# Attention's branch between the last two gate slices, and the mixed state rounded on ScalarE

## What was changed

In `recurrence_part` ScalarE takes gate halves 7 to 9 ahead of both splits of slices 6 and 7 (before: halves 8 and 9 between them). Slice 6 now uses the place of slice 4 again, and slice 7 has the third place for itself. In `mix_part` TensorE multiplies attention's branch between slice 6 and slice 7, and ScalarE splits weight piece 1 before it takes the last two gate halves. VectorE adds the branches once, in place; ScalarE rounds the sum to the high part, and VectorE subtracts for the low part one pair of chunks later. The first term of the output products waits for the rounding, the second for the low part. The load of expert chunk 2 waits for the end of all gate slices, since the third place overlaps it.

```diff
@@ recurrence_part, ScalarE
-            take_gates(act, m, 7, 8)
+            take_gates(act, m, 7, 10)
             split_gate(act, m, WHOLE + 2)
-            take_gates(act, m, 8, 10)
             split_gate(act, m, WHOLE + 3)
             take_gates(act, m, 10, 12)
@@ mix_part, SyncE
             if i == RING + 1:
+                sp.wait_ge(m.gate_done, 2 * GATES)
                 load_expert_chunk(sp, m, a, 2)
-                sp.wait_ge(m.gate_done, 2 * GATES)
                 load_expert_chunk(sp, m, a, TOP)
@@ mix_part, TensorE
         gate_in_parts(pe, m, WHOLE + 2)
-        gate_in_parts(pe, m, WHOLE + 3)
         for j in range(4):
             branch("att", j, 0, 2 * j * P, 0)
+        gate_in_parts(pe, m, WHOLE + 3)
...
-                       (lambda p, k: pe.wait_ge(gated, k // 2 + 1)) if i == 0 else None)
+                       (lambda p, k: pe.wait_ge(gated if p == 1 else rounded, k // 2 + 1)) if i == 0 else None)
@@ mix_part, ScalarE
+        def round_mixed(j):
+            act.wait_ge(summed, j + 1)
+            act.activation(mixed_hi[:, 2 * j:2 * j + 2, :], mixed[:, 2 * j:2 * j + 2, :], ACT.Copy).then_inc(rounded, 1)
+
         split(0)
-        take_gates(act, m, 12, 16)
+        take_gates(act, m, 12, 14)
         split(1)
+        take_gates(act, m, 14, 16)
         act.preload_act_table_set("natural_log_exp_and_others")
         split(2)
+        round_mixed(0)
         split(3)
+        for j in range(1, 4):
+            round_mixed(j)
@@ mix_part, VectorE
         split_low(0)
-        split_low(1)
...
+        def rest_of_mixed(j):
+            dve.wait_ge(rounded, j + 1)
+            x, hi, lo = (y[:, 2 * j:2 * j + 2, :] for y in (mixed, mixed_hi, mixed_lo))
+            dve.tensor_tensor(lo, x, hi.bitcast(F32), ALU.subtract).then_inc(gated, 1)
+
+        split_low(1)
         for j in range(4):
             gate("att", j, 0, mixed[:, 2 * j:2 * j + 2, :])
         split_low(2)
         for j in range(4):
             x = mixed[:, 2 * j:2 * j + 2, :]
-            hi, lo = (y[:, 2 * j:2 * j + 2, :] for y in (mixed_hi, mixed_lo))
             gate("rwkv", j, 1, part[:, :, :])
             dve.drain()
-            dve.tensor_tensor(hi, x, part[:, :, :], ALU.add)
             dve.tensor_tensor(x, x, part[:, :, :], ALU.add)
-            dve.drain()
-            dve.tensor_tensor(lo, x, hi.bitcast(F32), ALU.subtract).then_inc(gated, 1)
-            if j == 1:
+            dve.drain().then_inc(summed, 1)
+            if j == 2:
                 split_low(3)
+            if j > 0:
+                rest_of_mixed(j - 1)
+        rest_of_mixed(3)
         split_low(4)
@@ program
-            m.gate_pairs = (first, second, third, first)
+            m.gate_pairs = (first, second, first, third)
```

More of the change, by code:

```diff
@@ L1531, in mix_part @@
     filled, drained = m.filled, m.drained
+    summed, rounded = sem("branches_summed"), sem("mixed_rounded")
     gated, squared, folded, x_done = sem("gated"), sem("m_squared"), sem("squares_folded"), sem("x_done")
```

## The program it belongs to

```python
p = h @ w_in
q, k, v, p_rwkv, p_gate = jnp.split(p, [...], axis=-1)
...
y_att = att.reshape(B, S, ATT_OUT_WIDTH).astype(x.dtype) @ w_att_out
y_rwkv = rwkv7_time_mix(p_rwkv, ...)          # ends with o @ w_rwkv_out
gates = jax.nn.sigmoid(p_gate.astype(jnp.float32)).astype(x.dtype)
mixed = gates[..., :D] * y_att + gates[..., D:] * y_rwkv
x = x + mixed @ w_out
x = x + hierarchical_moe(rms_norm(x, norm2_gain), ...)
```

## Where the time went without the edit

| | before |
|---|---|
| time, median of 3 runs | 1388.93 us (1387.55 to 1391.21) |
| profiled execution | 1387.61 us, its span 1385.7 us |
| TensorE matmul busy | 1184.9 us (86%) |
| VectorE busy | 744.1 us (54%) |
| ScalarE busy | 490.4 us (35%) |
| mean bandwidth of the DMA queues | 252 GB/s |
| mean granted TensorE clock | 0.937 of full speed |

### Its profile

The page is one execution under the profiler, slowest core; times in us unless marked ns, Lnnn a source line. Parts: engine busy times, 40 slices in busy tenths (PEclk is TensorE's granted clock), DMA queues, the critical chain, the costliest instruction groups (busy, mean ns, idle before and its releaser), DMA issues.

```text
span 1385.7 us, 22574 instructions
## 1 busy us (share of the span) xinstructions
PE 1184.9 (86%) x9519; PEld 945.5 (68%) x9519; DVE 744.1 (54%) x1148; ACT 490.4 (35%) x674; POOL 2.9 (0%) x12
## 2 busy tenths in 40 slices
PE   7999999999475674736656999999999999999998
PEld 6988798995131221312122898899998998899997
DVE  5484855665010110101001899887777899877776
ACT  4542433422000000000000655744446565744444
POOL 0000000000000000000000000000000000000000
PEclk9999999999886778868788999999999999999999
DMA  8841204898999999999999835576665435676650
GB/s 263 283 138 34 90 4 153 278 398 316 426 428 426 425 426 428 427 426 426 426 426 395 291 122 150 161 219 185 183 182 183 146 115 161 188 204 190 186 153 31
DMA packets 180985, 349.50 MB, mean 252 GB/s; under 512 B 8140, under 2 KB 154737, under 8 KB 167954
## 3 DMA queue, kind: packets, MB, share of 16 engines
q1 hardware_dynamic: 180394, 347.40, 69.3%
q10 hardware_dynamic: 488, 0.62, 0.2%
HBM read 346.93 MB, written 3.43 MB: 253 GB/s over the span
## 4 chain that ended last, share of the span: by engine, by line
PE 59%; DMA 17%; DVE 2%; issue 2%; SPq 1%; ACT 1%; DVEq 1%; ACTq 0%
PE ps L2710 25%; PE ps L2746 12%; DMA expert_ring<-in_w_expert_up 7%; PE ps L1910 6%; DMA expert_top<-in_w_expert_up 4%; PE ps L1941 3%; DMA expert_early<-in_w_expert_up 2%; DMA expert_ring<-in_w_expert_gate 2%; PE ps L1595 2%; PE ps L1898 2%; PE ps L1955 2%; PE ps L2722 2%; PE ps L2684 2%; DMA expert_ring<-in_w_expert_down 1%; SPq L2045 1%
## 5 line engine op out<-in xcount | busy, mean ns | idle before, releaser
L1910 PE MATMUL ps<-expert_ring,w_slot 128*32 128x512 f32 x640 | 117.0, 722 | 99.7 <-DMA expert_ring<-in_w_expert_gate 47.0
L3058 DVE TENSOR_TENSOR w_lo<-expert_early,w_hi 128x2048 fp32r<-128x2048 f32 x80 | 182.8, 2291 | 26.1 <-ACT w_hi L2852 22.8
L1983 DVE TENSOR_TENSOR hT<-ps,hT 128x512 f32<-128x512 f32 x8 | 8.5, 1065 | 346.6 <-PE ps L1910 346.6
L2852 ACT ACTIVATE w_hi<-expert_early 128x2048 fp32r<-128x2048 f32 x80 | 153.0, 1919 | 56.4 <-PE ps L2746 33.8
L1910 PEld LDWEIGHTS ps<-expert_ring,w_slot 128*32 128x32 f32 x640 | 30.3, 129 | 164.5 <-issue 164.5
L2710 PE MATMUL ps<-x_hi,w_hi 128*128 128x256 f32 x960 | 134.2, 282 | 0.0
L2710 PE MATMUL ps<-x_hi,w_lo 128*128 128x256 f32 x960 | 134.1, 282 | 0.0
L2710 PE MATMUL ps<-x_lo,w_hi 128*128 128x256 f32 x960 | 132.3, 280 | 0.0
L2710 PEld LDWEIGHTS ps<-x_hi,w_hi 128*128 128x128 f32 x960 | 122.9, 188 | 3.8 <-issue 1.6
L2710 PEld LDWEIGHTS ps<-x_hi,w_lo 128*128 128x128 f32 x960 | 123.0, 190 | 0.0
L2710 PEld LDWEIGHTS ps<-x_lo,w_hi 128*128 128x128 f32 x960 | 121.0, 188 | 0.0
(11 more groups left out here) (516 smaller groups left out, 2149.8 us busy)
## 6 DMA issues: line engine op xcount, KB each, us to landing
expert_ring<-in_w_expert_gate SPq DMA_DIRECT2D x22, 2048.0 KB, 29.2
expert_ring<-in_w_expert_up SPq DMA_DIRECT2D x18, 2048.0 KB, 30.6
expert_early<-in_ffn_up SPq DMA_DIRECT2D x36, 1024.0 KB, 6.1
expert_ring<-in_w_expert_down SPq DMA_DIRECT2D x14, 2048.0 KB, 29.7
w_slot<-in_w_in SPq DMA_DIRECT2D x27, 1024.0 KB, 5.5
expert_early<-in_w_in SPq DMA_DIRECT2D x20, 1024.0 KB, 6.0
expert_early<-in_ffn_down SPq DMA_DIRECT2D x18, 1024.0 KB, 5.0
expert_early<-in_w_expert_gate SPq DMA_DIRECT2D x6, 2048.0 KB, 26.5
```

The costliest lines, as they stand in the source:

```text
L1910: mm = pe.matmul(m.ps[rows_of(e), b, :], x_quad[:, k, rows_of(e)], w[e][:, k, :], start=(k == 0), stop=(k == KC - 1))
L2852: act.activation(w_hi[:, half_slot(l, i), :], raw_slot(m, i), ACT.Copy).then_inc(S["w_hi"], 1)
L3058: dve.tensor_tensor(w_lo[:, s, :], raw_slot(m, i), w_hi[:, s, :].bitcast(F32), ALU.subtract).then_inc(S["w_lo"], 1)
```

## Timing with the edit

The edit hardly moved the run time (+0.31%).

The kernel with the change took 1392.01 us (median of 10 runs, 1389.67 to 1393.61), the kernel before 1387.97 us (10 runs, 1385.17 to 1391.21). The ratio is 1.0031, with a 95% interval of 1.0021 to 1.0041: about 4.3 us slower by the ratio (the medians lie 4.0 us apart). The profiled execution took 1393.61 us, the longest of the ten, with a span of 1391.8 us, so its trace shows the loss at its largest.

The account below looks back on a forecast made before the run. TensorE was taken to set the end between 247 and 290 us, stopping for VectorE's third low half: +2.6 us later, less 0.7 us of matmuls already done, about +1.9 us. Forecast 1390.6 us, within 1387.0 to 1394.0.

Parts of the forecast that it names:

- same: Whole kernel: the outcome of no clear change in time, given chance 0.80, against faster 0.07 and slower 0.13.
- The block's end: End of the recurrence's block: both splits come after slice 4's last half, so the next block begins at about 255.5, not 254.39 us.
- VectorE's third low half: Before the output projection: the low half of the third chunk pair, which TensorE awaits, comes at 289.4 against 286.8 us.
- The row of sigmoid, table load, ScalarE's copy and VectorE's rest: After the last gate slice: 0.39, 1.28, 1.92 and 2.29 us follow in a row, ending at 279.2 instead of 276.3 us.
- way to a closed stop: Before the output projection: if the table load and the later split are hidden, TensorE's stop closes, giving 1387 us.
- count of eleven operations: VectorE before the third low half: eleven operations of 0.69 us, mostly 0.61 apart, drains and a split, about 10.2 us, before 10.6.
- The four operations removed from VectorE: VectorE in the mixing stage: their removal only shortens a chain that begins later.
- way to a clear slowdown: Expert stage: later weight pieces and expert chunks make each hand-over slip by more, 1394.5 us; slower had chance 0.13.
- what follows hands a shift on one for one: After the stop before the output projection: routing, the experts' transfers and the second layer pass on any shift unchanged.
- the sum of +2.6 and -0.7 us: At the stop before the output projection: later third low half, less six more matmuls done by TensorE, about +1.9 us.

## Review

### Why the prediction was right in its path and short by the clock

The forecast was 1390.6 us (its sum, +1.9 us, gives 1390.8), with 0.80 on "same"; measured were 1392.01 us and a ratio of 1.0031 (1.0021 to 1.0041), +4.3 us: small, but slower. The main cause of the outcome is twofold. When TensorE was kept busy with unused matmuls through its stops, the granted clock stayed at 1.00 there in the trace, and the changed kernel was only 1.7 us slower than before (ratio 1.0012, 1.0003 to 1.0020); that is the later path that was forecast. The other 2.6 us or so were matmuls at half the granted clock behind the stops, and the forecast had no term for them. That the time still lay within the stated 1387.0 to 1394.0 us is owed to the width of that range, and in part to luck: the three runs of before from which the forecast started had a median of 1388.93 us, ten had 1387.97.

- The block's end, forecast 1.1 us later: right. Both splits of the last gate slices wait for slice 4, SyncE's last load waits for them, and the block began 8.06 us behind gate half 9 (the last half of slice 4) instead of 6.95. The forecast named only the stop of 2.19 us before the output products; TensorE also stood at the block's end, and that stop grew from 1.40 to 2.51 us. With nothing changed but ScalarE's order there and the places of the slices, the kernel was 3.1 us slower (ratio 1.0022, 1.0013 to 1.0030); in its trace 2.56 us were lost before the expert gather, 1.1 by the later start and 1.45 by a half clock some 32 us later.
- VectorE's third low half (the low part of the mixed state's third pair of chunks, for which TensorE stops), forecast 2.6 us later: right at full clock. With the stops filled it came 42.2 us behind gate half 9; before it was 39.4 us.
- The row of sigmoid, table load, ScalarE's copy and VectorE's rest (the high and the low part of weight piece 2), forecast as what decides VectorE's start: right in its times (the rest ended at 280.2 us, forecast 279.2, and 1.5 us of half clock lie ahead of it), but not as the bound. The forecast's way to a closed stop was 1387 us if the table load and the later split were hidden. With the copy put ahead of the last gate halves VectorE started 4.2 us earlier, and the third low half still came with a 1.70 us stop of TensorE, since VectorE then waited for the recurrence's banks and had the same chain in front; the kernel was still 2.6 us slower than before (ratio 1.0019).
- What then held the third low half was the order on VectorE, which the forecast had in its count of eleven operations but did not single out: the low halves came one pair later, so that the last pair's gating and sum stood ahead of it. Making the third low half right behind the second took about 2.9 us off the changed kernel (ratio to before 1.0010 instead of 1.0031); in the trace it ended 1.3 us earlier and one of TensorE's two stops was gone. That the rest of the 2.9 us is clock was not shown.
- The four operations removed from VectorE, forecast to bring nothing on the path: right. The rounding on ScalarE alone, with all else as before, left the time at a ratio of 1.0000 (0.9989 to 1.0010): 12 operations ahead of the third low half became 11, and waits for the banks and for ScalarE took more than the one saved (11.2 us instead of 10.6).
- The forecast's way to a clear slowdown, with each hand-over of the expert stage slipping by more: it did not come. The gather began 5.67 us later and the whole program ended 6.1 us later.
- The step that failed is "what follows hands a shift on one for one", applied right behind the stops: the sum of +2.6 and -0.7 us put the longer stops' effect on TensorE's speed at nothing, without a reason. The output products did not run at the same speed behind them: twelve matmuls took 2.76 us instead of 1.60, with the granted clock at 0.50 between 292 and 296 us (1.00 before). In the profiled execution, the slowest of ten, the two stretches at half clock cost 1.5 us at 255 us and 2.5 us at 291 us: 6.05 us were lost from gate half 9 to the expert gather, and 2.06 with the stops filled.

The Trainium skill's page "TensorE: Matmul & The Clock Gate", section "Part 1: The HAM clock gate", says that TensorE's clock has two states, half and full, and that idling drops it to half. The traces agree: the granted clock was 1.00 or 0.50 with means of the two between, and in the mixing stage it fell only inside a stop or within 1.5 us behind one.

What stays open: which stop lowers the clock in a given run. One trace of each kernel was taken. Behind the stop before the output products it showed half clock in the changed kernel, with the block's part alone (ScalarE's order and the places), with the rounding alone and with either of the two reorderings, but not in the kernel before, whose stop of 2.19 us was the longest single one there. The parts' costs (3.1 us for the block's part, 0 for the rounding) therefore cannot be expected to add up to 4.3.

### What to carry to other kernels

Taking work off an engine shortens a path only if what waits for that engine's result comes earlier: here a lag of one pair put two other operations ahead of the result, and four removed operations bought nothing. When a change lengthens a stop of TensorE, read the granted clock and the time of equal matmuls behind the stop, and give the half-clock stretch a term of its own in the sum. A cheap test of that term is to fill the stop with matmuls that nothing uses, on the kernel before as well as on the changed one.

### What the runs showed of the hardware

Stops of 2.2 and 2.5 us among dense matmuls could be followed by half clock or not: a stop of 2.19 us before the output products was followed by full clock in the trace of the kernel before and one of 2.18 us by half clock with the block's part of the change alone; a stop of 2.51 us at the block's end was followed by half clock in the changed kernel and one of 2.50 us by full clock in the other. A shorter stop of 1.70 us, the only one there with the copy put ahead of the last gate halves, was followed by half clock (twelve matmuls in 2.76 us). Adding 31 matmuls in the stops made the changed kernel about 2.6 us faster.
